# Hybrid decoder layer: modulation rows in four column tiles, eight load slots, x loaded first, bias among the transposed rows

### Which function is being tuned?

```python
mod = (c_act @ w_ada[l] + b_ada[l])[:, None, :]          # c_act = silu(c), w_ada (1024, 6144)
shift1, scale1, gate1, shift2, scale2, gate2 = jnp.split(mod, 6, axis=-1)
h = rms_norm(x, mix_norm_pre[l]) * (1.0 + scale1) + shift1
y = hybrid_mixer(h, rope_a, rope_i, w_in[l], ...)        # h @ w_in, then attention and gated delta rule
x = x + gate1 * rms_norm(y, mix_norm_post[l])
h = rms_norm(x, ffn_norm_pre[l]) * (1.0 + scale2) + shift2
y = hierarchical_moe(h, ...)                             # 16 experts, two for each token
x = x + gate2 * rms_norm(y, ffn_norm_post[l])
```

### Which lines change?

- The eight steps of a half of rows 0 to 3 go to four column tiles of 32: step `j` uses columns `32 * (j % 4)` up, with the column of `silu(c)` broadcast to 32 columns. The four partial rows stand at partitions 0, 32, 64 and 96 of the bank. The turning product now takes all 128 partitions as weights, against a column that is 1 at each of those four partitions and 0 elsewhere (`K_FIRST`).
- The eight halves have eight slots, and are loaded without a wait between them. Both parts of x are loaded ahead of them. The loads of `w_in` come in the order q, then halves 8 and 9, then k and v.
- The bias is loaded as 48 more of the transposed rows and added by VectorE as it takes the columns. The bias products are dropped from rows 0 to 3 and 6 to 9.
- Transposes of x stand between the rows; ScalarE takes `h1` 0 to 3 and VectorE 4 to 7; the first product of the front waits for each `h1` block by itself.

```diff
+def modulated_start():
+    h1 = [("h1", f) for f in range(KD)]
+    return ([("ada", 0), ("ada", 1), ("adac", 0), ("ada", 2), ("adac", 1)] + h1[:3] + [("adac", 2)] + h1[3:4]
+            + [("ada", 3), ("adac", 3)] + h1[4:])
...
         early = [W[:, 2, 4 * n:4 * n + 4, :].rearrange("p k (u n) -> p (k u) n", u=2) for n in range(2)]
+        early += [A.rearrange("p k (u n) -> p (k u) n", u=2) for A in (C[:, 0:4], C[:, 4:8], C[:, 8:12], V[:, :, :])]
         def ada_slot(k):
-            return early[k % 2] if k in (2, 3, 6, 7) else AR[:, k % 2]
+            return early[k - 2] if 2 <= k < 8 else AR[:, k % 2]
...
                 for k in halves:
-                    last = k - 4 if k < 10 else k - 2
-                    if last >= 0:
+                    last = 7 if k in (8, 9) else k - 2
+                    if k >= 8:
                         sp.wait_ge(ada_used, last + 1)
...
+            sp.dma_start(rows[R_BIAS:N_ROWS, :], b_ada.rearrange("(k n) -> k n", n=P)).then_inc(rows_in, 16)
             sp.dma_start(sq[:, :, :], sq_c.rearrange("p (a n) -> p a n", n=P)).then_inc(consts_in, 16)
             sp.dma_start(col[:, :], col_c).then_inc(consts_in, 16)
-            ada(0, 1)
             sp.dma_start(X[:, 0:2, :], x[0:256, :].rearrange("(t p) d -> p t d", p=P)).then_inc(x_in, 16)
-            ada(2, 3)
             sp.dma_start(X[:, 2:4, :], x[256:512, :].rearrange("(t p) d -> p t d", p=P)).then_inc(x_in, 16)
-            ada(4, 5, 6, 7)
-            for name in ("q", "k"):
-                weights(name)
-            sp.wait_ge(ada_used, 8)
+            ada(0, 1, 2, 3, 4, 5, 6, 7)
+            weights("q")
             ada(8, 9)
+            weights("k")
             weights("v")
...
-                took(("adac", n), dve.tensor_copy(mod[:, 4 * j:4 * j + 4], bank(("adac", n))[:, 0:4]))
+                took(("adac", n), dve.tensor_tensor(mod[:, 4 * j:4 * j + 4], bank(("adac", n))[:, 0:4],
+                                                    cols[:, R_BIAS + 4 * n:R_BIAS + 4 * n + 4], ALU.add))
...
                     for j in range(KD):
-                        ins = mm(b[0:1, 256 * u:256 * u + 256], ccol[:, j:j + 1], ada_slot(k)[:, j, :], j == 0, False)
-                    ins.then_inc(ada_used, 1)
-                    ins = mm(b[0:1, 256 * u:256 * u + 256], sq[0:12, M_ID, n:n + 1],
-                             bada[:, 256 * u:256 * u + 256], False, True)
+                        part = slice(32 * (j % 4), 32 * (j % 4) + 32)
+                        ins = mm(b[part, 256 * u:256 * u + 256], ccol[:, j:j + 1].to_broadcast([P, 32]),
+                                 ada_slot(k)[:, j, :], j < 4, j >= 4)
+                    if u == 0:
+                        ins.then_inc(ada_used, 1)
                 end(ins)
+            def ada_cols(n):
+                b = begin(("adac", n))
+                taken(("ada", n))
+                pe.sem_inc(ada_used, 1)
+                for j in range(4):
+                    ins = mm(b[:, j:j + 1], modrow(n, n)[:, j * P:(j + 1) * P], col[:, K_FIRST:K_FIRST + 1])
+                end(ins)
...
             def ada(n, k):
...
-                mm(b[:, :], ones[:, :], ada_sum[:, n % 2, :], True, False)
-                end(mm(b[:, :], sq[0:12, M_ID, n:n + 1].to_broadcast([12, P]), bada[:, :], False, True))
+                as_column = 6 <= n < 10
+                ins = mm(b[:, :], ones[:, :], ada_sum[:, n % 2, :], True, as_column)
+                if not as_column:
+                    ins = mm(b[:, :], sq[0:12, M_ID, n:n + 1].to_broadcast([12, P]), bada[:, :], False, True)
+                end(ins)
...
                 for k in range(KD):
+                    if name == ("rope", "q", 0):
+                        taken(("h1", k))
                     ins = mm(b[:, :], w[:, k, m * P:(m + 1) * P], HT[:, k, :], k == 0, k == KD - 1)
...
-            pe.wait_ge(s["xn_done"], TB)
-            for f in range(KD):
-                four_transposes(("h1", f), lambda t: XN[:, t, f * P:(f + 1) * P])
-            taken(("h1", KD - 1))
-            taken(("h1", KD - 2))
```

More of the change, by code:

```diff
@@ L63 @@
 K_EVEN = K_DUMMY + 1
-N_COL = K_EVEN + NE
+K_FIRST = K_EVEN + NE
+N_COL = K_FIRST + 1
 (R_C, R_PRE1, R_PRE2, R_CONV) = (0, KD, 2 * KD, 3 * KD)
-N_ROWS = R_CONV + 4 * 12
+R_BIAS = R_CONV + 4 * 12
+N_ROWS = R_BIAS + 48
 def constants():
@@ L105, in constants @@
     col[:, K_DUMMY] = 2 * T + 1 + i
+    col[:, K_FIRST] = i % 32 == 0
     return sq.reshape(P, N_SQ * P), col
@@ L179, in extras @@
     return [(nm, cc) for nm, cc in todo if cc < TB and not (nm == "sq" and c == 0)]
+def modulated_start():
+    h1 = [("h1", f) for f in range(KD)]
+    return ([("ada", 0), ("ada", 1), ("adac", 0), ("ada", 2), ("adac", 1)] + h1[:3] + [("adac", 2)] + h1[3:4]
+            + [("ada", 3), ("adac", 3)] + h1[4:])
 def plan_products():
     plan = [(("rows",), "v")]
[L185 to L190, removed]
+    for name in modulated_start():
+        plan.append((name, "a" if name[0] == "h1" and name[1] < 4 else "v"))
     for i, it in enumerate(front()):
@@ L314, in layer_kernel @@
         ada_in = [sem(f"ada_in{n}") for n in range(2)]
-        ada_early = [sem(f"ada_early{n}") for n in range(2)]
+        ada_early = [sem(f"ada_early{n}") for n in range(8)]
         product_done, vector_took, scalar_took = sem("product_done"), sem("vector_took"), sem("scalar_took")
@@ L410, in layer_kernel @@
         early = [W[:, 2, 4 * n:4 * n + 4, :].rearrange("p k (u n) -> p (k u) n", u=2) for n in range(2)]
+        early += [A.rearrange("p k (u n) -> p (k u) n", u=2) for A in (C[:, 0:4], C[:, 4:8], C[:, 8:12], V[:, :, :])]
         def ada_slot(k):
-            return early[k % 2] if k in (2, 3, 6, 7) else AR[:, k % 2]
+            return early[k - 2] if 2 <= k < 8 else AR[:, k % 2]
         def ada_sem(k):
-            return ada_early[k % 2] if k in (2, 3, 6, 7) else ada_in[k % 2]
+            return ada_early[k] if k < 8 else ada_in[k % 2]
         def ada_ready(eng, k):
-            loads = k // 4 + 1 if k < 8 else k // 2 - 1
+            loads = 1 if k < 8 else k // 2 - 3
             eng.wait_ge(ada_sem(k), 16 * loads)
         def modrow(n, k):
-            return (HT[0:1, 6 + k % 2, :] if n < 4 else XN[0:1, k % 2, 0:512])
+            return (HT[:, 6 + k % 2, :] if n < 4 else XN[0:1, k % 2, 0:512])
         sv = lambda n: IW[:, 4 * n:4 * n + 4]
@@ L531, in _ @@
             sp.dma_start(rows[R_PRE2:R_PRE2 + KD, :], ffn_pre.rearrange("(k n) -> k n", n=P)).then_inc(rows_in, 16)
-            sp.dma_start(rows[R_CONV:N_ROWS, :], conv_w.rearrange("j (m n) -> (j m) n", n=P)).then_inc(rows_in, 16)
+            sp.dma_start(rows[R_CONV:R_BIAS, :], conv_w.rearrange("j (m n) -> (j m) n", n=P)).then_inc(rows_in, 16)
+            sp.dma_start(rows[R_BIAS:N_ROWS, :], b_ada.rearrange("(k n) -> k n", n=P)).then_inc(rows_in, 16)
             sp.dma_start(sq[:, :, :], sq_c.rearrange("p (a n) -> p a n", n=P)).then_inc(consts_in, 16)
             sp.dma_start(col[:, :], col_c).then_inc(consts_in, 16)
-            ada(0, 1)
             sp.dma_start(X[:, 0:2, :], x[0:256, :].rearrange("(t p) d -> p t d", p=P)).then_inc(x_in, 16)
-            ada(2, 3)
             sp.dma_start(X[:, 2:4, :], x[256:512, :].rearrange("(t p) d -> p t d", p=P)).then_inc(x_in, 16)
-            ada(4, 5, 6, 7)
-            for name in ("q", "k"):
-                weights(name)
-            sp.wait_ge(ada_used, 8)
+            ada(0, 1, 2, 3, 4, 5, 6, 7)
+            weights("q")
             ada(8, 9)
+            weights("k")
             weights("v")
@@ L763, in _ @@
                 act.activation(XN[:, t, :], X[:, t, :], ACT.Copy, scale=rstd[:, t:t + 1]).then_inc(s["xn_done"], 1)
-            act.dma_start(g1p[:, :], bc(mix_post, D)).then_inc(post1_in, 16)
-            act.dma_start(g2p[:, :], bc(ffn_post, D)).then_inc(post2_in, 16)
             act.wait_ge(s["angle_set"], 1)
@@ L780, in _ @@
             act.wait_ge(s["acol_done"], 1)
-            for f in range(1, KD, 2):
+            act.wait_ge(s["trig_set"], 2)
+            for f in range(4):
                 name = ("h1", f)
                 product_ready(act, name)
-                if f < 3:
-                    act.wait_ge(s["trig_set"], 2)
                 ins = act.activation(HT[:, f, :], bank(name), ACT.Identity, scale=acol[:, 0, f:f + 1],
@@ L788, in _ @@
                 took(name, ins)
+            act.dma_start(g1p[:, :], bc(mix_post, D)).then_inc(post1_in, 16)
+            act.dma_start(g2p[:, :], bc(ffn_post, D)).then_inc(post2_in, 16)
             seq = rotated()
@@ L1115, in mod_cols @@
                 product_ready(dve, ("adac", n))
-                took(("adac", n), dve.tensor_copy(mod[:, 4 * j:4 * j + 4], bank(("adac", n))[:, 0:4]))
-            for n in range(5):
-                if n < 4:
+                took(("adac", n), dve.tensor_tensor(mod[:, 4 * j:4 * j + 4], bank(("adac", n))[:, 0:4],
+                                                    cols[:, R_BIAS + 4 * n:R_BIAS + 4 * n + 4], ALU.add))
```

(29 more changed lines are left out.)

### What did one profiled run look like?

The page is one execution under the profiler, slowest core; times in us unless marked ns, Lnnn a source line. Parts: engine busy times, 40 slices in busy tenths (PEclk is TensorE's granted clock), DMA queues, the critical chain, the costliest instruction groups (busy, mean ns, idle before and its releaser), DMA issues.

```text
span 1050.4 us, 15376 instructions
## 1 busy us (share of the span) xinstructions
PE 923.5 (88%) x5885; PEld 457.5 (44%) x5885; DVE 492.9 (47%) x1034; ACT 334.8 (32%) x659; POOL 151.2 (14%) x147
## 2 busy tenths in 40 slices
PE   4999999999999499897989799999993699999970
PEld 1454444344345465565656444444553233333420
DVE  2167735458877576675434431012226434343415
ACT  0433313334442145331453400000321234443422
POOL 0011101000000551141511000000000233333210
PEclk9999999999999799899999999999995799999995
DMA  9966544420200000002000334224604389998206
GB/s 277 371 230 209 174 130 150 160 72 9 81 1 0 2 3 2 1 2 82 2 2 2 114 128 160 80 80 133 207 40 181 117 303 310 315 307 313 68 26 246
DMA packets 92478, 133.64 MB, mean 127 GB/s; under 512 B 9252, under 2 KB 66796, under 8 KB 91896
## 3 DMA queue, kind: packets, MB, share of 16 engines
q1 hardware_dynamic: 84544, 122.81, 34.1%
q0 software_dynamic: 4608, 8.40, 2.3%
q10 hardware_dynamic: 3256, 1.47, 0.5%
HBM read 128.47 MB, written 12.58 MB: 134 GB/s over the span
## 4 chain that ended last, share of the span: by engine, by line
PE 78%; DVE 12%; issue 3%; DMA 3%; ACT 3%; POOL 1%; SPq 0%; ACTq 0%; DVEq 0%; POOLq 0%; PEldq 0%
PE ps L1682 73%; DVE IW L1248 2%; DVE st L1247 2%; PE ps L2095 1%; PE ps L1844 1%; PE ps L1691 1%; DMA BIG<-in_w_ada 1%; DMA BIG<-in_w_in 1%; DVE BIG L1269 1%; PE ps L2117 1%; DVE BIG L1651 0%; DVE BIG L1652 0%; DMA BIG<-token_rows 0%; DMA XN<-xs_rows,order 0%; DVE BIG L1646 0%
## 5 line engine op out<-in xcount | busy, mean ns | idle before, releaser
L1682 PE MATMUL ps<-HT,BIG 128*128 128x512 f32 (+1 forms) x656 | 304.2, 605 | 5.1 <-DMA BIG<-in_w_in 3.0
L1682 PE MATMUL ps<-BIG,HT 128*64 (+1 forms) x832 | 229.2, 603 | 7.5 <-ACT HT L1019 3.5
L1682 PE MATMUL ps<-BIG 64*64 64x64 f32 (+9 forms) x1328 | 182.5, 337 | 28.9 <-DVE BIG L1571 7.7
L1682 PEld LDWEIGHTS ps<-HT,BIG 128*128 128x128 f32 (+1 forms) x656 | 117.6, 189 | 145.9 <-issue 136.4
L1682 PEld LDWEIGHTS ps<-BIG 64*64 64x64 f32 (+3 forms) x1328 | 94.1, 157 | 109.4 <-issue 93.7
L1682 PEld LDWEIGHTS ps<-BIG,HT 128*64 128x64 f32 (+1 forms) x832 | 78.4, 147 | 142.2 <-issue 142.2
L716 POOL DMA_INDIRECT XN<-xs_rows,order x16 | 18.5, 1153 | 316.1 <-DVEq L1598 247.7
L1104 DVE SCALAR_TENSOR_TENSOR IW<-BIG,ccol,IW 128x256 f32<-128x256 f32 x112 | 57.0, 508 | 4.0
L1427 DVE TENSOR_TENSOR BIG<-BIG,ps 128x512 f32<-128x512 f32 x16 | 11.0, 688 | 96.5 <-PE ps L1682 96.5
L726 POOL DMA_INDIRECT token_rows<-XN,home x16 | 41.5, 2592 | 78.3 <-DVE XN L1624 44.6
L1682 PEld LDWEIGHTS ps<-X,BIG 64*64 64x64 f32 x992 | 34.3, 141 | 24.2 <-issue 15.0
(11 more groups left out here) (306 smaller groups left out, 1057.0 us busy)
## 6 DMA issues: line engine op xcount, KB each, us to landing
BIG<-in_w_ada SPq DMA_DIRECT2D x24, 1024.0 KB, 5.8
BIG<-in_w_in SPq DMA_DIRECT2D x12, 2048.0 KB, 9.1
BIG<-in_w_expert_gate SPq DMA_DIRECT2D x16, 1024.0 KB, 5.7
BIG<-in_w_expert_up SPq DMA_DIRECT2D x16, 1024.0 KB, 9.6
BIG<-in_w_expert_down SPq DMA_DIRECT2D x16, 1024.0 KB, 7.9
BIG<-in_w_out SPq DMA_DIRECT2D x2, 2048.0 KB, 7.9
BIG<-token_rows SPq DMA_DIRECT2D x4, 1024.0 KB, 7.9
X<-in_x SPq DMA_DIRECT2D x2, 1024.0 KB, 14.0
```

Of the source, the lines that this page charges most:

```text
L1682: return pe.matmul(o, a, b, start=first, stop=last)
```

### How fast was the old version?

| what | value |
|---|---|
| median of 3 runs | 1053.48 us (1052.52 to 1057.99) |
| the profiled execution, its own time | 1052.2 us |
| span of the profiled execution | 1050.4 us |
| TensorE busy | 923.5 us, 88% of the span |
| VectorE, ScalarE, GpSimd busy | 492.9, 334.8, 151.2 us |
| TensorE's share of the chain that ended last | 78% |
| granted clock of TensorE, mean over the span | 0.948 |

### What was expected?

The prediction took TensorE as the bound before the front, and the DMA engines after the change. A start 12.5 us earlier plus 3.5 for bias, less 2 for the clock, gave 14 less: 1039.5 us, 8 in 10 between 1034.5 and 1046.

### What happened to the run time?

Run time went down by 1.4%.

| | before | after |
|---|---|---|
| median of the runs timed together | 1055.74 us (1052.52 to 1058.65) | 1038.53 us (1037.97 to 1041.56) |
| ratio, 95% interval | | 0.9856 (0.9823 to 0.9889) |
| span of the profiled execution | 1050.4 us | 1036.1 us |
| TensorE busy | 923.5 us | 899.9 us |
| start of the front | 58.6 us | 51.1 us |

The account below looks back on a forecast made before the run.

Parts of the forecast that it names:

- TensorE is the bound ahead of the front, and an earlier start passes through: Before the front: TensorE works without a gap from 13.49 to 52.45 us; the front, a TensorE chain, passes an earlier start on.
- In the tiles the rows take less time than their loads: Rows 0 to 3: in four column tiles some 32.5 us of row products shrink well below their loads' time.
- The last half lands near 38 us: Loads before the front: 11.8 MB, of which 2.8 by 13.4 us and then about 354 GB/s, end near 38 us.
- From there to the front 8 us, a start at 46: Behind the last half: products 1 us, copy to scale about 3, evictions 4 to 5; front starts at 46, 12.5 earlier.
- Four bias products at 0.9 us each: In the front: four bias products leave TensorE's path, near 0.9 us each by estimate, 3.5 us more gained.
- The clock takes 2 us: TensorE's clock: idling between loads, and a stretch of transposes already granted 0.72, cost 2 us of the gain.
- Rival: tiles that do not overlap, 1046: Rows 0 to 3: without overlap, row products stay about 29 us behind a later first load; time near 1046, no separate chance.
- Rival: a half-rate front that also waits for loads, 1056: Front's first 30 us at half clock, halves 10 to 13 keep VectorE and TensorE waiting: 16 us more, 1056; no separate chance.

### Why the prediction's total held and some of its terms did not

The forecast was 1039.5 us, 14 us less. Measured were 1038.53 us, 0.9856 of the time before. The main cause is that the four column tiles take the modulation rows off TensorE's critical path, so that the front can start 7.5 to 9.5 us earlier; with the tiles undone alone the kernel took 1047.4 us (0.9961) and the front started at 59.9 us, not 51.1. The second cause is the bias: with four products fewer, the stretch between two fixed copies in the front is 4.98 us shorter, and with them put back alone it was again 106.65 us long, the kernel 1042.88.

- **TensorE is the bound ahead of the front, and an earlier start passes through.** Right. A start earlier by 7.5 us was still 7.45 at the front's first copy, and the lead never shrank below that.
- **In the tiles the rows take less time than their loads.** Right. A half of a row, one load of 1 MB, fell from 3.6 us of products to 1.07 at full rate and 1.93 at half rate; its load takes 3.0. The page "TensorEngine Tiling (Array Packing)" of the Trainium skill, section "Theoretical Speedup", gives up to 4 times for 32 columns. At full rate the traces show 3.4 times, 1.07 us for 3.61.
- **The last half lands near 38 us.** This size was off: it was there at 41.4 in the one trace that shows it for this kernel, 3.4 us later. The forecast's own terms, 2.8 MB by 13.4 us and 9.0 MB more at 354 GB/s, add up to 38.9 and not 38. The bytes were right: 13.4 us at 237 GB/s and then some 324 to 349 make the forecast's 11.8 MB at 39.0. The half is released 2.4 us after that mean; why was not tested.
- **From there to the front 8 us, a start at 46.** The step itself was right: 41.4 to 49.3 when the changed kernel was profiled a second time. The start came at 51.1 in the first profile and 49.1 in the second, since the landing was late and, in the first, TensorE was late as well.
- **Four bias products at 0.9 us each.** Under-sized: 1.25 us each, 4.98 in all. The estimate took the product and left out what its place in the chain costs.
- **The clock takes 2 us.** The granted clock of 0.72 beside the transposes, on which the forecast leaned, is there after the change too (0.73) and costs no more than before. What is new is the time ahead of it: waiting between loads, TensorE runs at half rate until 35 or 41 us. In the first profile this ended the rows at 44.4 us, where they ended at 42.5 in the second, a cost of 1.9 us; in the second profile it cost the front nothing. Kept busy with unread products TensorE started the front at 48.5 us instead of 51.1, but the kernel took 1039.55 us and was no faster, so no run shows that the half rate costs the changed kernel time in the end. The Trainium skill has this in "TensorE: Matmul & The Clock Gate", section "What's actually happening": "the default state is throttled, and activity releases the throttle". The traces agree where TensorE waits 1.1 to 1.5 us between halves, with 1.93 us for a half, and where it is kept busy, with 1.07; one below had almost no waits and stayed at half rate.
- **Rival: tiles that do not overlap, 1046.** The price was well placed: without tiles the kernel took 1047.4.
- **Rival: a half-rate front that also waits for loads, 1056.** It did not occur. Apart from the stretch beside the transposes the clock was up before the front began, and TensorE waited for no load between the front's start and 310 us.

So the total came out by compensation, and that it hit within 1 us is luck. In the first profile the start was 5 us later than forecast. Of this 2 were the charge for the clock, paid there, and 3 the late landing. The bias brought 1.5 more than forecast, and 1.9 us came in later stages, which nobody had forecast. In the second profile the start was 3 us late and the later stages brought 2.6. Part of these is where low-clock stretches fall. Another 1.6 us is one wait of TensorE near 600 us, 6.64 us long before and 5.04 after; it was 6.31 in the changed kernel kept busy, so it is no sure gain of the change, and its cause stays open.

The parts also depend on each other. The tiles alone, put on the kernel before, brought nothing (1053.26 us, 0.9991), though taking them away costs 9. Their front started at 56.6 us. Three things held it back: TensorE at half rate nearly to the end (kept busy, the front started at 53.4 and the ratio was 0.9967); the two loads of post-norm weights, 1 MB, ahead of the last halves (put back there in the changed kernel, they moved each later half by 2.5 us); and one turning and four blocks of transposes more behind the last row. The third was not run alone. With TensorE kept busy in both, it takes 9.6 us from the last half's products to the front with the tiles alone and 7.3 in the changed kernel, so an estimate from these rows is some 2 us. The eight slots brought nothing: with four the loads came at the same 3.0 us and the ratio was 0.986. The loads of x ahead of the rows and the new order of the `w_in` loads were not undone by themselves.

### What carries over to other kernels?

When a stage goes from TensorE-bound to load-bound, list what stands behind the last load and what travels ahead of it: here 1 MB there delayed the end by 2.5 us, and more slots help only if a load waits for one. Price TensorE's instructions in a stretch with gaps at half rate, from rows that show it, and expect the time of its rise to differ from one execution to the next. Price an instruction on the critical chain by how much the chain moves without it, not by its own duration.

### What was not expected of the hardware?

- The granted clock reads 1.00 in the stretch 26 to 39 us, in which a half takes 1.93 us against 1.07 at full rate. The records of the clock in these traces begin only where it first rises. Until then the durations of equal instructions are the only evidence.
- The same code came to full rate at 41 us in one execution and at 35 in another, and the front started at 51.1 and 49.1.
- With the tiles alone TensorE was still at half rate at 46 us, where two turnings took 3.57 us against 1.97 with TensorE kept busy, although since 39.4 it had had one gap, of 0.95 us.
- The low-clock stretches of the later stages move with the start. A kernel whose front began 2 us earlier stood at 0.93 and not 0.95 in the stretch 360 to 640 us and was no faster in the end; another, 2.6 us earlier, had given that back by 779 us, 1.3 us of it at a longer wait of TensorE near 590 us. Gains of 2 to 3 us in one stage can vanish that way.
